# Expert weights by whole rows: all gates first, then all ups, in the same four PSUM banks

### What does this kernel compute?

```python
def swiglu(x, w_gu, w_dn):
    g, u = jnp.split(x @ w_gu, 2, axis=-1)          # w_gu: 1024 x 2816, gates then ups
    return (jax.nn.silu(g) * u) @ w_dn               # w_dn: 1408 x 1024

def moe_swiglu(h, router_w, router_b, w_gu, w_dn):
    ...
    _, idx = lax.top_k(logits + router_b.astype(jnp.float32), TOP_K)
    ...
    for ex in range(N_EXPERTS):
        y = y + gates[:, ex:ex + 1] * swiglu(xf, w_gu[ex], w_dn[ex])
```

### Which lines change?

A GU unit becomes one row of 1408 gates (units 0 to 7) or of 1408 ups (units 8 to 15). The gates fill four banks (`p_gates`, `p_ups`, 352 columns of each); ScalarE writes their silu into `act` in two instructions of 704 columns, and the ups then go into the same four banks. VectorE multiplies `act` in place in two instructions of 704 columns after unit 15. The turns of the tokens and of the first two parts of `act` stand behind unit 15, those of the other two behind units 16 and 17. The count of products, their shapes and the bytes read stay the same.

```diff
-MUNIT = 2 * 2 * 352
-ECH = 352
+MUNIT = 4 * 352
+ECH = 2 * 352
...
-    X_USES, A_USES = (3, 4), (0, 1, 2, 5)
-    AT_Y, AT_SILU, AT_PART_A, AT_PART_X = 4, (8, 12, 16, 20), (11, 15, 19, 23), 21
+    X_USES, A_USES = (0, 1), (2, 3, 4, 5)
+    AT_Y, AT_SILU, AT_ACT, AT_PART_A, AT_PART_X = 4, 9, 18, (20, 21, 22, 23), 19
...  SyncE
-                        src = wgu[bass.ds(e, 1), :, 2 * k:2 * k + 2, :, c * ECH:(c + 1) * ECH].rearrange("e p j h n -> p (e j) h n")
-                        sp.dma_start(gu(raw, u), src).then_inc(landed[s].sem, 32)
+                        src = wgu[bass.ds(e, 1), :, j, half, :].rearrange("e p n -> p (e n)")
+                        sp.dma_start(raw[:, s, :], src).then_inc(landed[s].sem, 32)
...  TensorE
-                pe.wait_ge(s_act.sem, s_act.at(tile * CH + (c + 1)))
+                pe.wait_ge(s_act.sem, s_act.at(tile * CH + (1 if c < 2 else 2)))
...
-                        for b in range(2):
-                            j = 2 * k + b
-                            start, stop = j == 0, j == J - 1
-                            for half, acc in ((0, pG), (1, pU)):
-                                pe.matmul(acc[:, c % 2, 0:ECH], xh[:, j, :], h[:, b, half, :], start=start, stop=False)
-                                pe.matmul(acc[:, c % 2, 0:ECH], xh[:, j, :], l[:, b, half, :], start=False, stop=False)
-                            for half, acc in ((0, pG), (1, pU)):
-                                mm = pe.matmul(acc[:, c % 2, 0:ECH], xl[:, j, :], h[:, b, half, :], start=False, stop=stop)
+                        for q in range(4):
+                            if half == 1 and j == 0 and q % 2 == 0:
+                                pe.wait_ge(s_silu.sem, s_silu.at(tile * CH + (q // 2 + 1)))
+                            acc = (pG, pU)[q // 2][:, q % 2, 0:ECH // 2]
+                            pe.matmul(acc, xh[:, j, :], h[:, q, :], start=start, stop=False)
+                            pe.matmul(acc, xh[:, j, :], l[:, q, :], start=False, stop=False)
+                        for q in range(4):
+                            acc = (pG, pU)[q // 2][:, q % 2, 0:ECH // 2]
+                            mm = pe.matmul(acc, xl[:, j, :], h[:, q, :], start=False, stop=stop)
...
-                    if u in (7, 11, 15):
-                        turn_a(tile, (u - 7) // 4)
-                    if u == 16:
+                    if u == 15:
                         pe.wait_ge(s_gather.sem, s_gather.at(tile * 16 + 32))
                         for half in range(2):
                             turn_x(use(tile, X_USES[half]), half)
-                    if u == 19:
-                        turn_a(tile, 3)
+                        for n in range(2):
+                            turn_a(tile, n)
+                    if u in (16, 17):
+                        turn_a(tile, u - 14)
...  ScalarE
-                    if u in AT_SILU:
-                        c = AT_SILU.index(u)
-                        a.wait_ge(s_used.sem, s_used.at(tile * NU + 4 * (c + 1)))
-                        a.wait_ge(s_act.sem, s_act.at(tile * CH + c))
-                        a.activation(silu[:], pG[:, c % 2, 0:ECH], ACT.Silu).then_inc(s_silu.sem, 1)
+                    if u == AT_SILU:
+                        a.wait_ge(s_used.sem, s_used.at(tile * NU + J))
+                        a.wait_ge(s_turned.sem, s_turned.at(NTURN * tile + 2))
+                        for half, acc in ((0, pG), (1, pU)):
+                            a.activation(act[:, half * ECH:(half + 1) * ECH].rearrange("p (q n) -> p q n", q=2), acc[:, :, 0:ECH // 2],
+                                         ACT.Silu).then_inc(s_silu.sem, 1)
...  VectorE
-                    if u in AT_SILU:
-                        c = AT_SILU.index(u)
-                        dve.wait_ge(s_silu.sem, s_silu.at(tile * CH + (c + 1)))
-                        dve.tensor_tensor(act[:, c * ECH:(c + 1) * ECH], silu[:], pU[:, c % 2, 0:ECH], ALU.mult).then_inc(s_act.sem, 1)
+                    if u == AT_ACT:
+                        dve.wait_ge(s_silu.sem, s_silu.at(tile * CH + 2))
+                        dve.wait_ge(s_used.sem, s_used.at(tile * NU + GU))
+                        for half, acc in ((0, pG), (1, pU)):
+                            piece = act[:, half * ECH:(half + 1) * ECH].rearrange("p (q n) -> p q n", q=2)
+                            dve.tensor_tensor(piece, piece, acc[:, :, 0:ECH // 2], ALU.mult).then_inc(s_act.sem, 1)
```

More of the change, by code:

```diff
@@ L304, in _ @@
             pe.sem_inc(K.sig("m_act").sem, 2)
+            pe.sem_inc(K.sig("m_silu").sem, 1)
             pe.sem_inc(K.sig("m_y").sem, 1)
@@ L320, in prime @@
     K.sig("m_act").base += 2
+    K.sig("m_silu").base += 1
     K.sig("m_y").base += 1
@@ L2955, in tail_stage @@
     CH, KU = D_EXPERT // ECH, J // 2
-    GU, DN = CH * KU, D_EXPERT // P
+    GU, DN = 2 * J, D_EXPERT // P
     NU = GU + DN
-    NTURN = CH + 2
     TA = ((0, 2), (2, 5), (5, 8), (8, 11))
-    X_USES, A_USES = (3, 4), (0, 1, 2, 5)
-    AT_Y, AT_SILU, AT_PART_A, AT_PART_X = 4, (8, 12, 16, 20), (11, 15, 19, 23), 21
+    NTURN = len(TA) + 2
+    X_USES, A_USES = (0, 1), (2, 3, 4, 5)
+    AT_Y, AT_SILU, AT_ACT, AT_PART_A, AT_PART_X = 4, 9, 18, (20, 21, 22, 23), 19
     assert NU % MRAW == 0 and NU % MSPLIT == 0
@@ L3010, in tail_stage @@
         idx = K.sb(ctx, "slot_tokens", [P, SLOT_TILES + 1], I32)
-        K.sb(ctx, "gap", [P, 1000])
+        K.sb(ctx, "gap", [P, 1000 - ECH // 2])
         tok, idx0 = K.sb(ctx, "token_ids", [P, NT], I32), K.sb(ctx, "first_tokens", [P, 1], I32)
@@ L3025, in gu, with chunk_of @@
         def gu(ring, u):
-            return ring[:, u % ring.shape[1], :].rearrange("p (j h n) -> p j h n", j=2, h=2)
+            return ring[:, u % ring.shape[1], :].rearrange("p (q n) -> p q n", q=4)
+        def chunk_of(u):
+            return divmod(u, J)
         def size(u):
@@ L3063, in _ @@
                     if u < GU:
-                        c, k = divmod(u, KU)
-                        src = wgu[bass.ds(e, 1), :, 2 * k:2 * k + 2, :, c * ECH:(c + 1) * ECH].rearrange("e p j h n -> p (e j) h n")
-                        sp.dma_start(gu(raw, u), src).then_inc(landed[s].sem, 32)
+                        half, j = chunk_of(u)
+                        src = wgu[bass.ds(e, 1), :, j, half, :].rearrange("e p n -> p (e n)")
+                        sp.dma_start(raw[:, s, :], src).then_inc(landed[s].sem, 32)
                     else:
@@ L3123, in turn_x @@
                 for j in range(4):
-                    mm = pe.transpose(pT[:, half ^ (0 if first else 1), j * P:(j + 1) * P], xg[:, 4 * half + j:D:J], K.ident[:])
+                    mm = pe.transpose(pT[:, half, j * P:(j + 1) * P], xg[:, 4 * half + j:D:J], K.ident[:])
                 mm.then_inc(s_turned.sem, 1)
@@ L3144, in _ @@
                     if u < GU:
-                        c, k = divmod(u, KU)
-                        if k == 0:
-                            pe.wait_ge(s_act.sem, s_act.at(tile * CH + (c - 1)))
+                        half, j = chunk_of(u)
+                        start, stop = j == 0, j == J - 1
+                        if u == 0:
+                            pe.wait_ge(s_act.sem, s_act.at(tile * CH))
                         pe.wait_ge(s_lo.sem, s_lo.at(tile * NU + (u + 1)))
                         h, l = gu(whi, u), gu(wlo, u)
-                        for b in range(2):
-                            j = 2 * k + b
-                            start, stop = j == 0, j == J - 1
-                            for half, acc in ((0, pG), (1, pU)):
-                                pe.matmul(acc[:, c % 2, 0:ECH], xh[:, j, :], h[:, b, half, :], start=start, stop=False)
-                                pe.matmul(acc[:, c % 2, 0:ECH], xh[:, j, :], l[:, b, half, :], start=False, stop=False)
-                            for half, acc in ((0, pG), (1, pU)):
-                                mm = pe.matmul(acc[:, c % 2, 0:ECH], xl[:, j, :], h[:, b, half, :], start=False, stop=stop)
+                        for q in range(4):
[7 more added lines that the diff above has]
+                            mm = pe.matmul(acc, xl[:, j, :], h[:, q, :], start=False, stop=stop)
                         mm.then_inc(s_used.sem, 1)
@@ L3164, in _ @@
                             pe.wait_ge(s_y.sem, s_y.at(tile + 1))
-                        for c in range(CH):
+                        for c in range(len(TA)):
                             if k == TA[c][0]:
@@ L3254, in _ @@
                         for half in range(2):
-                            part_x(use(tile, X_USES[half]), half, half ^ 1)
+                            part_x(use(tile, X_USES[half]), half, half)
             n = SLOT_TILES
@@ L3406, in _ @@
             for tile in range(1, SLOT_TILES + 1):
-                pool.wait_ge(s_turned.sem, s_turned.at(2 if tile == 1 else NTURN * (tile - 2) + 7))
+                pool.wait_ge(s_turned.sem, s_turned.at(2 if tile == 1 else NTURN * (tile - 2) + 4))
```

### Where does the old version spend its time?

The page is one execution under the profiler, slowest core; times in us unless marked ns, Lnnn a source line. Parts: engine busy times, 40 slices in busy tenths (PEclk is TensorE's granted clock), DMA queues, the critical chain, the costliest instruction groups (busy, mean ns, idle before and its releaser), DMA issues. The chain is left out here.

```text
span 2722.2 us, 51322 instructions
## 1 busy us (share of the span) xinstructions
PE 2487.1 (91%) x19059; PEld 2166.3 (80%) x19059; DVE 1609.3 (59%) x2330; ACT 1393.5 (51%) x2117; POOL 398.1 (15%) x571
## 2 busy tenths in 40 slices
PE   6998969999789999899799888888999999999993
PEld 4887958778578888788677788777999999999992
DVE  3255566665752332222311588547898988888885
ACT  4234655554323333212222566416888888787873
POOL 1133122221141000011200333042000000000003
PEclk9998989999999999999899899888999999999996
DMA  7530000000541222223254000309999999999994
GB/s 269 204 127 3 18 5 3 3 3 3 194 159 47 74 73 72 83 77 124 76 213 150 31 16 13 120 39 343 380 388 381 386 382 382 385 378 385 375 382 192
DMA packets 258494, 472.22 MB, mean 173 GB/s; under 512 B 25085, under 2 KB 197757, under 8 KB 252197
## 3 DMA queue, kind: packets, MB, share of 16 engines
q1 hardware_dynamic: 250848, 445.67, 46.4%
q0 software_dynamic: 4416, 14.70, 1.4%
q10 hardware_dynamic: 3076, 9.71, 0.9%
HBM read 453.54 MB, written 16.48 MB: 173 GB/s over the span
## 5 line engine op out<-in xcount | busy, mean ns | idle before, releaser
L3378 DVE TENSOR_TENSOR m_lo<-m_raw,m_hi 128x1408 fp32r<-128x1408 f32 (+1 forms) x459 | 649.0, 1456 | 69.6 <-ACT m_hi L3237 68.9
L3237 ACT ACTIVATE m_hi<-m_raw 128x1408 fp32r<-128x1408 f32 (+1 forms) x459 | 550.6, 1246 | 52.6 <-DMA m_raw<-moe_w_gu 36.4
L195 DVE TENSOR_TENSOR w_lo<-w_raw,w_hi 128x1024 fp32r<-128x1024 f32 (+1 forms) x132 | 162.0, 1231 | 487.3 <-ACT w_hi L190 486.5
L213 PE MATMUL acc<-w_hi,h_hi 128*128 128x512 f32 (+1 forms) x1120 | 432.7, 386 | 18.5 <-PEq L2798 7.8
L215 PE MATMUL acc<-w_hi,h_lo 128*128 128x512 f32 (+1 forms) x1120 | 425.7, 380 | 0.0
L214 PE MATMUL acc<-w_lo,h_hi 128*128 128x512 f32 (+1 forms) x1120 | 425.5, 380 | 0.0
L190 ACT ACTIVATE w_hi<-w_raw 128x1024 fp32r<-128x1024 f32 (+1 forms) x134 | 135.1, 1012 | 458.9 <-PE acc L215 408.4
L213 PEld LDWEIGHTS acc<-w_hi,h_hi 128*128 128x128 f32 x1120 | 213.7, 191 | 80.0 <-issue 33.9
L215 PEld LDWEIGHTS acc<-w_hi,h_lo 128*128 128x128 f32 x1120 | 213.3, 190 | 34.4
L214 PEld LDWEIGHTS acc<-w_lo,h_hi 128*128 128x128 f32 x1120 | 213.9, 191 | 32.7
L3155 PE MATMUL p_gates<-m_hi,x_hi 128*128 128x352 f32 x544 | 181.3, 333 | 5.0 <-DVE m_lo L3378 5.0
(11 more groups left out here) (407 smaller groups left out, 4961.6 us busy)
## 6 DMA issues: line engine op xcount, KB each, us to landing
m_raw<-moe_w_gu SPq DMA_DIRECT2D x272, 704.0 KB
m_raw<-moe_w_dn SPq DMA_DIRECT2D x187, 512.0 KB
ada_w<-ada_w SPq DMA_DIRECT2D x40, 1024.0 KB, 4.9
w_raw<-ffn_w_gu SPq DMA_DIRECT2D x88, 256.0 KB, 2.9
w_raw<-w_in_o SPq DMA_DIRECT2D x24, 512.0 KB, 5.7
w_raw<-ffn_w_dn SPq DMA_DIRECT2D x22, 512.0 KB, 3.6
w_raw<-w_in_e SPq DMA_DIRECT2D x28, 384.0 KB, 5.0
scratch_y_slots<-y_slot ACTq DMA_DIRECT2D x18, 512.0 KB, 6.2
```

The costliest lines, as they stand in the source:

```text
L195: eng.tensor_tensor(lo, self.raw_of(c, k), hi, ALU.subtract).then_inc(self.lo.sem, 1)
L213: eng.matmul(out, hi, whi[:, b, :], start=first, stop=False)
L3237: a.activation(whi[:, u % MSPLIT, 0:size(u)], raw[:, s, 0:size(u)], ACT.Copy).then_inc(s_hi.sem, 1)
L3378: dve.tensor_tensor(wlo[:, u % MSPLIT, 0:n], raw[:, u % MRAW, 0:n], whi[:, u % MSPLIT, 0:n], ALU.subtract).then_inc(s_lo.sem, 1)
```

### How long did it take before?

| what | value |
|---|---|
| median time | 2724.75 us |
| profiled execution: its own time, its span | 2724.3 us, 2722.2 us |
| expert stage, roughly | 1860 to 2680 us of the span, 17 tiles |
| TensorE, VectorE, ScalarE busy over the span | 91%, 59%, 51% |
| 2003 to 2600 us: units split by VectorE (GU + down) | 203 + 132 |
| 2003 to 2600 us: VectorE, ScalarE waiting for weights or high parts | 46.0 us, 23.9 us |
| 2003 to 2600 us: rate of the transfers, by fortieths | 362 to 407 GB/s |
| 2003 to 2051 us: TensorE's transposes of tokens (8), of `act` (11) | 1.1 us, 1.9 us busy |
| pitch of 128x352 and 128x512 products, in the timeline | 0.16 us, 0.23 us |

### Did it help?

The kernel now needs 6.1% more time.

The change takes the kernel from 2723.14 us to 2891.03 us (medians of 4 runs each): a ratio of 1.0611, 95% interval 1.0591 to 1.0631, or some 168 us. Spread over 17 tiles that is 9.9 us in each. The length of a tile can be read without any model from the issues of the gathers, one in each tile: 48.27 us before, 57.97 us after on the mean of 15 tiles, a difference of 9.70 us.

What follows compares the result with a forecast made beforehand. The prediction took TensorE to bound the expert stage, with transfers only keeping up. It summed 2725 us, 119 us of waits and 22 us of clock to 2866 us, range 2820 to 2915 us.

Steps and rivals of the forecast that it cites:

- TensorE bounds the stage: Expert stage: TensorE is busy 597 of 597 us at full clock, so a wait lengthens the tile by its own length.
- The wait for the silu: Behind unit 7, ups wait for ScalarE's table load (1.28 us), 704 columns (0.75 us), signals and drain: 2.4 us a tile.
- The wait for the turned parts: Behind unit 15, down units wait for act through VectorE's program order: 6.3 us with signals, 4.6 us lost a tile.
- Both waits together: Behind units 7 and 15: 7.0 us in each of 17 tiles, 119 us.
- The clock: First down units run at half speed after the grant falls in most tiles' longer wait: about 1.3 us a tile, 22 us.
- The other side: Expert stage: transfers set the pace; 5,632-byte pieces lift them to 407 GB/s, time about 2675 us; chance of faster 0.05.

### Why the prediction held its range and direction, and where it missed

The forecast was 2866 us, within 2820 to 2915 us; 2891.03 us was measured.

The main cause of the slower time is the loss of cover: with gates and ups in the same four PSUM banks, TensorE, which had no idle time in this stage, must stand still twice in each of 17 tiles, and the clock falls behind the waits. Of the 168 us about 56 us are the clock (filling the waits with products that nobody reads, which shortens neither by more than 0.1 us, took the kernel from a ratio of 1.0611 to 1.0407), and the other 112 us are the waits. The tiles say the same without the ratios: 48.27 us before, 54.94 us with the waits filled and the grant at 1.00, 57.97 us after the change, so 6.67 us of waits and 3.03 us of clock in each, 113 and 52 us over 17.

**TensorE bounds the stage, so a wait costs its length.** This held. With ScalarE's table load for the silu moved ahead of its wait, TensorE's idle time behind the gates fell from 2.30 to 1.03 us and the kernel took 40 us less, 22 us of it the 1.27 us in 17 tiles. With the loads, units and banks of the change kept, but silu and the turns of `act` reading other rows so that TensorE waits for neither, the tile was 49.53 us: 48.27 us as before the change and one other wait of 1.29 us, behind VectorE's product, that remained.

**The wait for the silu, 2.4 us.** This held. The table load of 1.28 us and a silu estimated at 0.75 us came out as 1.283 and 0.757 us, the idle time as 2.30 us.

**The wait for the turned parts, 6.3 us from the last ups to the first down unit, 4.6 us of them lost.** It was 5.88 us; TensorE was idle for 3.33 us of it and turned tokens and `act` in the rest, in part at half clock. Both waits together were forecast at 7.0 us a tile; with the clock kept up by filling products the tile was 6.67 us longer than before. The chain was VectorE's program order, as the forecast had read it: doing the two splits ahead of the product took 36 us off the kernel (30 us by the tiles), though VectorE then came late to the product in every second tile.

**The clock, 1.3 us a tile or 22 us.** This is the term that was mis-sized: 56 us were measured by the ratios, 52 us by the tiles. The forecast let the clock fall behind the longer wait alone and in most tiles. In the trace it fell behind the longer wait in all 17 tiles, and behind the silu, after only 2.30 us of idle time, in 8 of 17; there a unit took 3.51 in place of 1.93 us. Behind the longer wait two down units and the turns between them ran largely at half speed, about 2.3 us of loss a time by estimate (the 3.03 us a tile, less 1.58 us in 8 tiles of 17), where 1.3 us had been forecast. The time stayed inside the range because the range had room for the 30 us or more by which this term fell short, and because the waits were put 6 us too high, which took a little of it back; that part was luck. The Trainium skill, TensorE: Matmul & The Clock Gate, section "HAM oscillation — how this bites in real kernels", describes a kernel that pays this transition anew on every pass of its loop; the trace here agrees, with 17 falls of 17 behind the longer wait.

**The other side: transfers set the pace, and larger pieces make the kernel faster.** It did not come: the transfers went from 382 to 314 GB/s, and no engine waited for them from 2050 to 2650 us. With TensorE waiting for neither silu nor turns the whole-row loads left the tile at 48.27 us and the one wait of 1.29 us, so rows of 5,632 bytes in place of 1,408 changed nothing that reached the end.

### What carries over to other kernels?

The second set of accumulators was worth here what stands between the last product into the first set and its release, a table load and a silu, and then a whole chain in another engine's program order. When a change opens a wait in a TensorE that had none, price the wait by its length and then the clock behind it, for every wait and not only for the longest: here that second term was about a third of the loss. Before giving such a change up, see what can be done before the wait: a throw-away silu of one column, ahead of the wait, was worth 40 us.

### What did the runs show of the hardware that was not expected?

- TensorE's wait for the silu, 2.30 us at the same place of every tile, was followed by a grant of 0.50 in 8 tiles of 17 and by 1.00 in the other 9: the first two, then every second one. With this wait at 1.03 us no tile fell. With the table load moved, VectorE's order changed and fewer filling products together, 1.37 us of idle time behind the turns of the tokens was followed by a fall in 9 tiles of 17. What decides between tiles with the same idle time was not tested.
- 25 products in a tile that nobody reads kept the grant at 1.00 through the two waits, which became 0.08 and 0.07 us shorter, and gave 56 us (52 us by the tiles).
- The table load took 1.283 us, and the silu began within 0.01 us of its end (2336.85 + 1.28, and 2338.14 us on ScalarE's timeline). The Trainium skill, ScalarE: Activation LUTs, section "What ACT_TABLE_LOAD costs", puts a switch at the same load and a drain of about 1.38 us more; here ScalarE had been idle for 7.20 us, and no such drain is seen in the 2.30 us for which TensorE waited. In the kernel before, where ScalarE was busy, it is not seen either: a rounding ended at 2108.96 us, the load ran from 2108.98 us, and the silu began at 2110.28 us. The traces decide here: 1.28 us on the path, and 1.27 us came off the wait when the load was moved.
